# A second modulation in columns, three w_ada tiles summed by TensorE, and an end made by halves

**Profiler page.** One profiled execution on the slowest core, in us unless ns is written; L12 is line 12 of the kernel. 1 busy time (PEld: TensorE's weight loads), 2 busy tenths in 40 slices (PEclk: granted clock), 3 DMA queues, 4 the chain that ended last, 5 costly groups with the idle time before them and its releaser, 6 DMA issues.

```text
span 633.7 us, 5895 instructions; the slowest of 8 cores (628.2 to 633.7 us)
## 1 busy us (share of the span) xinstructions
PE 466.1 (74%) x1838; PEld 231.1 (36%) x1844; DVE 371.8 (59%) x989; ACT 169.5 (27%) x399; POOL 124.9 (20%) x139
## 2 busy tenths in 40 slices
PE   2468899998998656686767778768767667676774
PEld 0027655553554632242333334324322222222221
DVE  0059899986887865655545655555555554343443
ACT  1168542234524211311311311221131131111112
POOL 2000000000000332223322322233232323233200
PEclk9997999999999879898999988789888898889788
DMA  8993988496969899999999999999999999999991
GB/s 234 341 312 103 311 287 231 158 293 235 337 221 315 319 302 337 345 338 337 328 336 344 339 342 340 322 344 335 342 337 343 335 341 338 330 344 336 340 337 39
DMA packets 30433, 192.46 MB, mean 304 GB/s; under 512 B 3329, under 2 KB 3585, under 8 KB 9793
## 3 DMA queue, kind: packets, MB, share of 16 engines
q0 software_dynamic: 18432, 134.23, 62.5%
q1 hardware_dynamic: 11970, 57.86, 27.8%
HBM read 191.55 MB, written 0.52 MB: 303 GB/s over the span
## 4 chain that ended last, share of the span: by engine, by line
DMA 58%; DVE 17%; PE 13%; issue 6%; ACT 2%; SPq 2%; POOL 1%; DVEq 0%
DMA wide_reg<-in_peer_uv,idx 23%; DMA ada_reg<-in_peer_uv,idx 19%; DMA macc<-in_peer_uv,idx 9%; PE ps L786 8%; DMA wide_reg<-in_w_in_t 5%; DVE conv_reg L1138 5%; DVE macc L1124 4%; PE ps L577 2%; DMA ada_reg<-in_w_ada 2%; DVE wide_reg L1065 2%; DVE wide_reg L1087 1%; PE ps L673 1%; ACT conv_reg L986 1%; SPq L469 1%; SPq L477 1%
## 5 line engine op out<-in xcount | busy, mean ns | idle before, releaser
L1435 DVE CUSTOM_DVE_ANT_0 wide_reg<-wide_reg,ps 128x1024 f32<-128x1024 f32 x63 | 76.9, 1221 | 94.9 <-DMA wide_reg<-in_peer_uv,idx 94.9
L1041 POOL DMA_INDIRECT ada_reg<-in_peer_uv,idx x52 | 48.9, 941 | 320.7 <-DVE idx L1375 210.8
L1435 DVE CUSTOM_DVE_ANT_0 wide_reg<-ada_reg,ps 128x1024 f32<-128x1024 f32 x52 | 63.5, 1221 | 76.8 <-DMA ada_reg<-in_peer_uv,idx 76.8
L786 PE MATMUL ps<-wide_reg 128*128 128x512 f32 x132 | 67.2, 653 | 19.0 <-ACT wide_reg L986 19.0
L786 PE MATMUL ps<-ada_reg,conv_reg 128*128 128x512 f32 x112 | 58.7, 673 | 29.8 <-ACT conv_reg L986 29.8
L1041 POOL DMA_INDIRECT wide_reg<-in_peer_uv,idx x63 | 59.4, 944 | 104.8 <-PE ps L786 103.3
L786 PE MATMUL ps<-wide_reg,conv_reg 128*128 128x512 f32 x120 | 60.7, 649 | 18.7 <-ACT conv_reg L986 18.7
L786 PE MATMUL ps<-ada_reg,wide_reg 128*128 128x512 f32 x96 | 50.9, 678 | 21.4 <-ACT wide_reg L986 21.4
L577 PE MATMUL ps<-wide_reg 128*128 128x158 bf16 (+2 forms) x480 | 57.1, 282 | 6.1 <-DVE wide_reg L1087 4.2
L992 ACT ACTIVATE conv_reg<-conv_reg 128x2 f32<-128x2 f32 x64 | 13.0, 203 | 144.4 <-DVE conv_reg L1435 144.4
L786 PEld LDWEIGHTS ps<-wide_reg 128*128 128x128 f32 x132 | 27.0, 211 | 60.1 <-issue 31.2
(11 more groups left out here) (186 smaller groups left out, 547.5 us busy)
## 6 DMA issues: line engine op xcount, KB each, us to landing
ada_reg<-in_w_ada SPq DMA_DIRECT2D x20, 1024.0 KB, 8.8
wide_reg<-in_w_in_t SPq DMA_DIRECT2D x20, 512.0 KB, 6.7
wide_reg<-in_w_out SPq DMA_DIRECT2D x4, 1024.0 KB, 13.6
qkv_reg<-in_wq_t SPq DMA_DIRECT2D x4, 1024.0 KB, 25.4
slab_reg<-in_xs SPq DMA_DIRECT2D x6, 512.0 KB, 22.6
qkv_reg<-in_w_ada SPq DMA_DIRECT2D x3, 1024.0 KB, 21.9
slab_reg<-in_wq_t SPq DMA_DIRECT2D x3, 1024.0 KB, 17.1
slab_reg<-in_bias SPq DMA_DIRECT2D x5, 288.0 KB, 7.4
```

What stands on the lines that cost most here:

```text
L786: last = nc.tensor.matmul(bank(F_BANKS + h), diag[n % DIAGS], uv_buf[n % PAIR_BUFS][:, D + h * HALF:D + (h + 1) * HALF], start=(n == 0), s ...
L1041: pool.indirect_dma_start(uv_buf[n % PAIR_BUFS], None, io["peer_uv"], bass.IndirectOffsetOnAxis(ap=idx[:, n:n + 1], axis=0)).then_inc(uv_i ...
L1435: nc.vector.tensor_tensor_reduce(prod, uv_buf[n % PAIR_BUFS][:, 0:D], banks(Y_BANKS), 1.0, 0.0, ALU.mult, ALU.add, dots[:, n:n + 1]).then_ ...
```

**Old kernel.**

| | us |
|---|---|
| time, median of 3 (lowest to highest) | 635.67 (635.27 to 639.32) |
| the profiled execution, its own time | 635.52 |
| its span on the slowest core | 633.7 |
| TensorE matmul, VectorE, ScalarE, GpSimd busy | 466.1, 371.8, 169.5, 124.9 |
| last value tile of the attention, 24 matmuls | 150.21 to 155.58 |
| VectorE takes y, after its last row sums | 193.58 |
| first gather issued | 215.74 |
| last 16 matmuls into f begin | 619.46 |

**Reference program.**

```python
mod_lat = silu(c) @ w_ada + b_ada
sh1, sc1, gt1, sh2, sc2, gt2 = split(mod_lat, 6)
h = rms_norm(x, g_pre_mix) * (1 + sc1) + sh1
y = token_mixer(h, ...)            # conv | attention, then w_out
x = x + gt1 * rms_norm(y, g_post_mix)
h = rms_norm(x, g_pre_ffn) * (1 + sc2) + sh2
# PEER, for each token and head:
#   q = h @ w_q; scores on 2 x 128 keys; top 16 of the pairs -> idx, g = softmax(top)
#   f += g * gelu(h . u_emb[idx]) * v_emb[idx]
out = x + gt2 * rms_norm(f, g_post_ffn)
```

**Change tried.** The rows of `w_ada` are put in another order, so that the two gates come first and shift and scale of the second modulation last. VectorE sums 13 tiles instead of 16; the last three are multiplied by TensorE, in four groups of 32 columns, on top of the column sums of `macc`, and the result is transposed, so that shift and scale lie along the partitions. The tokens are only normalised as rows (`xn`), transposed, and modulated on the way out of PSUM, four blocks by ScalarE and four by VectorE. The token-major `h2` that the dots need is transposed back from `h2T` behind the first key scores. The gate of the end is made later. The last value tile (64 keys) is made as two halves of 256 columns side by side. VectorE sums the four channel tiles before the two LayerNorm means, which are then one matmul each. Two query weights are loaded earlier and one 512 KB load is gone. The first head's scores are searched in PSUM. The weights of a pair are made right behind its last dot, the last two picks are single, and the root mean square of f and the output are made by halves.

```diff
         prod = wide.take(D)
         ada_reg.again()
         PAIR_BUFS = 10
-        uv_buf = [ada_reg.take(2 * D) for _ in range(4)] + [macc[:, 0:2, :].rearrange("p a n -> p (a n)")]
+        uv_buf = [ada_reg.take(2 * D) for _ in range(4)] + [macc[:, 2:4, :].rearrange("p a n -> p (a n)")]
         uv_buf += [wide.take(2 * D) for _ in range(4)] + [first_pair]
+        col_rows = uv_buf[5][:, 0:HALF]
         conv_reg.again()
         qh = conv_reg.take(2, P)
...
         S_BANKS = [3, 5]
-        GATE_BANKS = [4, 5, 6, 0, 1]
+        GATE_BANKS = [4, 5, 5, 6]
+        ROW_BANK = 6
+        COL_BANK = 7
         PT_BANKS = 0
         O_BANK = 7
         Y_BANKS = 2
-        H2T_BANKS = 0
+        H2T_BANKS = 2
         F_BANKS = 5
         Q_BANKS = [0, 1]
...
@@ -447,11 +459,27 @@
         MODS_BEFORE_CENTRED = 2
         NADA = 2 * KD
         EARLY = KD + 1
-        MODB = 8
+        ROW_SUMS = NADA - 3
+        h2T_by_act = range(KD // 2)
+        h2T_by_dve = range(KD // 2, KD)
         BATCH = 2
-        BATCHES = NPICK // BATCH
+        BATCHES = NPICK // BATCH + 1
+        def picks(b):
+            if b >= BATCHES - 2:
+                return range(NPICK - BATCHES + b, NPICK - BATCHES + b + 1)
+            return range(b * BATCH, (b + 1) * BATCH)
+        last_picks = {picks(b)[-1]: b for b in range(BATCHES)}
         PER_HEAD = TOPK // BATCH
+        V_HALF = D_NA // 2
+        def last_rows(u):
+            return slice(0, KEY_ROWS[-1]) if u < HEADS // 2 else slice(HD, HD + KEY_ROWS[-1])
...
+            def load_query_weights(h):
+                sp.dma_start(wq[h], io["wq_t"][h]).then_inc(wq_in[h], 16)
+            load_query_weights(0)
             for m in range(EARLY + ADAS, NADA):
                 load_mod(m)
-            sp.dma_start(wq[0], io["wq_t"][0]).then_inc(wq_in[0], 16)
+                if m == NADA - 2:
+                    load_query_weights(1)
...
+            def mean_of(c0, signal):
+                nc.tensor.matmul(bank(LN_BANK)[:, c0:c0 + OWN], mean_w[:], conv_sq[:, 0, :], start=True,
+                                 stop=True).then_inc(signal, 1)
...
                 project(number[("k", c, 0)], 2, i, KEY_HALF)
             def project_v(t):
                 cols = slice(t * P, t * P + KEY_ROWS[t])
+                if t == TT - 1:
+                    n = number[("v", t, 0)]
+                    wait_read(pe, last_in_bank(n))
+                    for i, (a, b, k) in enumerate([(a, b, k) for a, b in PARTS for k in range(KD)]):
+                        for side in range(2):
+                            last = nc.tensor.matmul(bank(bank_of[n])[HD * side:HD * side + HD, 0:V_HALF], hp[:, k, b, cols],
+                                                    wv_part[:, k, a, V_HALF * side:V_HALF * (side + 1)], start=(i == 0),
+                                                    stop=(i == len(PARTS) * KD - 1))
+                    last.then_inc(piece_mm, 1)
+                    return
                 make(number[("v", t, 0)], [(hp[:, k, b, cols], wv_part[:, k, a]) for a, b in PARTS for k in range(KD)])
...
                                  start=True, stop=True).then_inc(gate_mm, 1)
+            def second_columns():
+                pe.wait_ge(biased, HEADS)
+                pe.wait_ge(macc_done, ROW_SUMS)
+                for j in range(4):
+                    nc.tensor.matmul(bank(ROW_BANK)[32 * j:32 * j + 32, :], ones[:, 0:32],
+                                     macc[:, 2 + j // 2, (j % 2) * HALF:(j % 2 + 1) * HALF], start=True, stop=False)
+                for m in range(ROW_SUMS, NADA):
+                    pe.wait_ge(ada_in[m % ADAS], 16 * (m // ADAS + 1))
+                    for j in range(4):
+                        last = nc.tensor.matmul(bank(ROW_BANK)[32 * j:32 * j + 32, :], silu_c[:, m % KD, :],
+                                                ada[:, m % ADAS, j * HALF:(j + 1) * HALF], start=False, stop=(m == NADA - 1))
+                last.then_inc(col_mm, 1)
+                pe.wait_ge(col_out, 1)
+                pe.wait_ge(att_done, PAIRS)
+                for c in range(4):
+                    last = nc.tensor.transpose(bank(COL_BANK)[:, c * P:(c + 1) * P], col_rows[:, c * P:(c + 1) * P], ident[:])
+                last.then_inc(cols_turned, 1)
...
                 for h in range(NH):
                     last = mix(k, h)
             last.then_inc(y_mm, 1)
-            for m in range(NH, MODB):
-                gate_rows(m)
+            second_columns()
             for half in range(2):
-                pe.wait_ge(h2_done, half + 1)
+                pe.wait_ge(xn2_done, half + 1)
                 for k in range(half * KD // 2, (half + 1) * KD // 2):
-                    last = nc.tensor.transpose(banks(H2T_BANKS)[:, k * P:(k + 1) * P], h2[:, k * P:(k + 1) * P], ident[:])
-                last.then_inc(h2T_mm, 1)
+                    last = nc.tensor.transpose(banks(H2T_BANKS)[:, k * P:(k + 1) * P], xn[:, k * P:(k + 1) * P], ident[:])
+                last.then_inc(xn2_turned, 1)
+            def tokens_of_h2():
+                for k in range(KD):
+                    last = nc.tensor.transpose(banks(Y_BANKS)[:, k * P:(k + 1) * P], h2T[:, k, :], ident[:])
+                last.then_inc(h2_ps_done, 1)
             def queries(h):
...
                 for s in range(2):
                     if h >= 1:
                         pe.wait_ge(q_out, 2 * h + s - 1)
                     for k in range(KD):
-                        if h == 0 and s == 0 and k == KD // 2:
-                            pe.wait_ge(h2T_dve, 1)
+                        if h == 0 and s == 0 and k in h2T_by_act:
+                            pe.wait_ge(h2T_act, h2T_by_act.index(k) + 1)
+                        if h == 0 and s == 0 and k in h2T_by_dve:
+                            pe.wait_ge(h2T_dve, h2T_by_dve.index(k) + 1)
                         last = nc.tensor.matmul(bank(Q_BANKS[s])[:, 0:P], wq[h][:, s, k * P:(k + 1) * P],
                                                 h2T[:, k, :], start=(k == 0), stop=(k == KD - 1))
                     last.then_inc(q_mm, 1)
...
                     if n == 0:
-                        wait_row_read(MODB - 1)
+                        pe.wait_ge(gate_read, 4)
                     for h in range(NH):
                         last = nc.tensor.matmul(bank(F_BANKS + h), diag[n % DIAGS],
                                                 uv_buf[n % PAIR_BUFS][:, D + h * HALF:D + (h + 1) * HALF], start=(n == 0),
                                                 stop=(n == NPICK - 1))
+                        if n == NPICK - 1 and h == 0:
+                            last.then_inc(f_half, 1)
                     last.then_inc(f_mm, 1)
             for h in range(3):
                 queries(h)
                 key_scores(h)
+                if h == 0:
+                    tokens_of_h2()
+                    for m in range(2, 4):
+                        gate_rows(m)
             for b in range(BATCHES):
                 h, part = divmod(b, PER_HEAD)
                 if part == 0 and h + 3 < PH:
...
+                cols = slice(half * HALF, (half + 1) * HALF)
+                act.wait_ge(x2_done, half + 1)
+                nc.scalar.activation(prod[:, cols], x_own[:, cols], ACT.Square, accum_out=total).then_inc(x2_ssq, 1)
+            act.wait_ge(x2_ssq, 2)
+            act.wait_ge(x2_ms, 1)
+            nc.scalar.activation(std[:, TT + 1:TT + 2], x2_rest[:, 0:1], ACT.Sqrt, bias=x2_rest[:, 1:2],
                                  scale=1.0 / D).then_inc(x2_std, 1)
-            nc.scalar.activation(spare[:, 1:2], eps[:], ACT.Exp)
-            act.wait_ge(h2T_mm, 1)
-            nc.scalar.copy(h2T[:, 0:KD // 2].rearrange("p k n -> p (k n)"), bank(H2T_BANKS)).then_inc(h2T_act, 1)
+            act.wait_ge(cols_done, 2)
+            for i in h2T_by_act:
+                act.wait_ge(xn2_turned, i // (KD // 2) + 1)
+                nc.scalar.activation(h2T[:, i, :], banks(H2T_BANKS)[:, i * P:(i + 1) * P], ACT.Identity,
+                                     bias=shift2[:, i:i + 1], scale=scale2[:, i:i + 1]).then_inc(h2T_act, 1)
             def copy_queries(h):
...
+                cols = slice(picks(b)[0], picks(b)[-1] + 1)
+                act.wait_ge(dot_done, picks(b)[-1] + 1)
                 nc.scalar.activation(gelu[:, cols], dots[:, cols], ACT.Gelu_apprx_tanh).then_inc(gelu_done, 1)
             copy_queries(0)
-            copy_scores(0)
-            nc.scalar.copy(banks(Y_BANKS), h2).then_inc(h2_ps_done, 1)
+            nc.scalar.activation(spare[:, 1:2], eps[:], ACT.Exp)
             exps(0)
             copy_queries(1)
             copy_scores(1)
...
             diagonals(BATCHES - 1)
             nc.scalar.activation(spare[:, 2:3], eps[:], ACT.Sqrt)
+            act.wait_ge(f_half, 1)
+            nc.scalar.activation(prod[:, 0:HALF], bank(F_BANKS), ACT.Square, accum_out=ssq[:, TT + 2:TT + 3]).then_inc(f_ssq, 1)
             act.wait_ge(f_mm, NPICK)
```

(127 more changed lines are left out.)

127 lines of the change are left out of this document (49 added, 78 removed).

**Predicted.** Gathers of about 3.12 us each were taken to set the pace, so only the two ends could move: the start net about zero, give or take 1.5 us, the end 3.6 us saved; 635.7 - 3.6 = 632.0 us, range 629.2 to 634.8.

**Outcome.** The edit saved 1.1% of the run time.

| | before | after |
|---|---|---|
| time, median (lowest to highest), us | 636.73 (635.27 to 639.32) | 629.51 (628.82 to 630.0) |
| runs | 4 | 4 |
| the profiled execution, its own time | 635.52 | 630.0 |
| span of its slowest core | 633.7 (core 2) | 628.2 (core 5) |

The ratio is 0.989, with a 95% interval of 0.9864 to 0.9916: the changed kernel is faster by 1.1%, some 7.2 us by the medians. The prediction was 632.0 us with a range of 629.2 to 634.8.

What follows compares the result with a forecast made beforehand.

Steps and rivals of the forecast that it cites:

- The gathers set the pace: From 240 to 618 us: gathers at about 3.12 us each bound the kernel, DMA engines 0.99 busy; nothing makes a gather smaller.
- The end: After the last product: TensorE's last records end near 624.2 us, the gated sums at 627.5 against 631.0; 3.6 us saved.
- y itself: Ahead of the queries: channel sums cost VectorE about 1.0 us, the last value tile (5.37 us) saves perhaps 2.2.
- the two sums over channels: On VectorE, ahead of y: the channel sums cost about 1.0 us.
- Query weights that are loaded earlier bring nothing by themselves: Ahead of the gathers: transfers fade out at 217 us, DMA share 0.12, so loading two earlier brings nothing by itself.
- The scores searched in PSUM: Between queries and first gather: scores read from PSUM give 0.4 us back.
- The way from y to the queries: Before the first gather: queries begin some 10.5 us after y instead of 9.0, 1.5 us worse.
- the 16 products of 32 columns: On TensorE behind y: about 7 us, sized from 4 products (8 records) that took 1.93 us.

**Why the prediction was right, with one term of the sum far off.**

The changed kernel took 629.5 us where 632.0 was forecast (the sum, 635.7 less 3.6, is 632.1), inside the range of 629.2 to 634.8 by 0.3 us. The gain was 7.2 us where 3.7 was forecast, and a gain of over 1% (it is 1.1%, interval 0.8 to 1.4) had been given a chance of 0.14. Part of the difference is the kernel before: 635.7 us was its time in the forecast and 636.7 us its median in the comparison. That the range held is in part luck, since one term missed by over 3 us. The time is the start of the 128 gathers, a stretch that the DMA engines set, and what follows the last of them.

- **The gathers set the pace, and nothing in the change touches them: right.** From the first gather to the last product both kernels take the same time, 404.7 and 404.6 us in the mean of the 8 cores, at a DMA share of 0.99.
- **The end: right, 3.6 us forecast, 3.25 measured.** Two things make it. TensorE no longer has the pair before the last still to add when the last product is done, since each pair's weights are made at once and the last two picks are single. And squares and sums go by halves. With the end alone put back as it was the kernel took 641.2 us against 638.4, and the way from the last product to the end 12.8 us against 9.1. The two were put back together, so what each is worth was not measured. On two of the 8 cores of the changed kernel this way takes 10.3 us, on the other six 8.4 to 8.6; on one of the slow two the granted clock was 0.69 while TensorE added the last rows, where a core of the six had 1.00. These two cores account for the 0.35 us that the end fell short.
- **y itself, 1.2 us earlier forecast, 1.6 measured: right.** The halves of the last value tile side by side took 2.81 us instead of 5.37, and from the tile's end to y both kernels take 36.9 to 37.0 us; with the tile made as before y came 2.4 us later. But the tile began 0.9 us later than before (149.0 against 148.1 us in the mean). The forecast had put 1.0 us on the two sums over channels, of 0.42 and 0.29 us each twice on VectorE ahead of the attention; that they are the cause wasn't tried.
- **Query weights that are loaded earlier bring nothing by themselves: right.** Loaded late again the kernel took 638.9 us against 638.4, and the first gather was issued 21.8 us behind y against 21.5; the loads fill 4 us in which the DMA engines otherwise stand still.
- **The scores searched in PSUM, 0.4 us forecast, about 0.25 measured: right.** From the first query matmul to the first search it took 4.63 us on five cores of the kernel before and 4.38 to 4.39 us on seven of the changed one. The mean fell by 0.56 us because three cores of the kernel before, and one of the changed kernel, ran the queries partly at a granted clock of 0.50, and took 5.4 to 6.0 us and 4.85 us. It wasn't tried alone.
- **The way from y to the queries, 1.5 us longer forecast, 1.7 us shorter measured: this is the step that failed.** The mechanism, that the shift and scale must pass TensorE, a copy and a transpose behind y, was right; the term for the 16 products of 32 columns was sized at 7 us and measured at 3.64 us (190.52 to 194.16 us on core 5), and that is nearly the whole miss: 10.5 less 3.4 is 7.1, and 7.3 us was read on that core. With the same products ordered so that neighbours lie in one group of columns the 32 records took 8.8 us and the kernel 643.4 us, 5.0 us more.

Why 7 us: the size was taken from the same form of product at the start of the kernel, where 8 records take 1.93 us. That row was the wrong one. The changed kernel has both, and these are the windows of the two stretches on core 5, from:to, length, busy of PE (TensorE's matmuls), PEld (its weight loads), DVE (VectorE), ACT (ScalarE) and POOL (GpSimd), PEclk (granted clock), DMA share, GB/s:

```profile
28.00:31.00 3.00, 1.94 (x8) 0.20 (x8) 0.00 (x0) 0.69 (x1) 0.00 (x0) 1.00 1.03 360
190.50:194.20 3.70, 3.66 (x33) 0.94 (x32) 2.99 (x6) 2.42 (x8) 0.00 (x0) 1.00 1.04 370
```

the timeline of the first of them:

```profile
29.00 1.94 PE L577 MATMUL ps<-qkv_reg,silu_c 128*32 128x512 f32 x8 [1.87 <-DMA qkv_reg<-in_w_ada]
```

and the records of the two lines of code (duration in ns, least/median/most):

```profile
L577 PE MATMUL ps<-qkv_reg,silu_c x24: 1059/1061/1062, 25.2 to 33.9; 128*32 128x512 f32 x24
...
L688 PE MATMUL ps<-ada_reg,silu_c x24: 592/592/592, 191.4 to 193.6; 128*32 128x512 f32 x24
```

A record takes 1.06 us at the start and 0.59 us behind y, although PEclk stands at 1.00 in both windows. In the first that is no reading: the clock records of this core's trace begin at 45.06 us (at 41.4 us or later on every core of every run), and where there is none the column shows 1.00. The lengths tell the level. Four transposes of 128 columns, which took 0.66 us behind y at a recorded 1.00 (2.4 GHz) and 1.11 us at a recorded 0.50 (1.2 GHz) in the kernel with all 16 tiles summed on VectorE, took this at the start:

```profile
39.67 1.11 PE L583 MATMUL ps<-ident_sb,conv_reg 128*128 128x128 f32 x4 [0.83 <-ACT conv_reg L913]
```

So the row for the size came from a stretch at the lower level, and the products behind y ran at the upper one. At the start TensorE worked 1.94 us and then waited 1.87 to 2.23 us for the next tile, over and over; behind y it came out of 7.13 us of matmuls without a gap. A wait as such doesn't do it: with all 16 tiles summed on VectorE, 8 records behind 1.72 us of idleness, ahead of which TensorE had worked for 7 us, took 0.59 to 0.62 us each. That the waits at the start are the cause is likely and wasn't tried. The Trainium skill, page "TensorE: Matmul & The Clock Gate", section "Seeing it yourself", warns that on trn2 the clock events of a trace have been seen to be unreliable. Here they agree with the lengths of the records where there are any (1.11 us at 0.50, 0.66 us at 1.00).

The main causes of the measured 7.2 us are thus two of nearly equal size: the first gather goes out 3.75 us earlier (210.33 instead of 214.08 us), and the end behind the last product is 3.25 us shorter. Of the first, the value tile gives about 2.5 us, of which 0.9 is lost again because it begins later. The three row sums moved from VectorE to TensorE give 2.2 us between y and the queries (7.37 us against 9.55 with all 16 tiles summed on VectorE, and 638.4 us against 640.8 in all). With all sums on VectorE it takes y 1.4 us later; the rest goes with a granted clock of 0.50 for the transposes behind y, on all 8 cores, where TensorE had been idle for 3.02 us. So the three sums also keep TensorE running. The scores searched in PSUM give about 0.25 us, and fewer cores at the lower clock ahead of the search some 0.3, which may be chance: of the six kernels with 0.8 to 0.9 us of idleness there (the changed kernel twice among them), 12 of 48 cores fell, and 3 of 8 of the kernel before. About 0.5 us is lost again between y and the queries: with all 16 tiles summed on VectorE the changed kernel takes 9.55 us there, where the kernel before took 9.10. The move pays because TensorE runs four products of 32 columns at once: 32 records 0.43 us apart would be 13.8 us (an estimate from the spacing within one group), and took 3.64, a factor of 3.8. The Trainium skill, page "TensorE: Matmul & The Clock Gate", section "Part 3: Packing small matmuls — row/col tiling", states 2.38 times for three tiles of 32 columns; the trace agrees in kind, with 3.8 for four.

**What to carry to other kernels.**

Size an operation from a row of the same form that was taken under the same conditions: compare the length of one record and what the engine did before, and make sure that the granted clock shown there is a record and not the want of one. Where a chain hangs on a few row vectors, products of 32 columns in neighbouring groups cost TensorE about a quarter if consecutive instructions change the group (3.64 us here, and 8.8 us group by group). Work that is moved to an engine can also keep that engine's clock up: count what it does to the steps behind it. And around a stretch that a transfer sets, look at its two ends: what the engine behind still has queued when the last row lands, and what stands between the last input and the first request.

**What the runs showed that was not expected.**

- The same form of matmul took 1.06 us in one stretch and 0.59 us in another of the same execution, with 1.00 shown as the granted clock of both; the first has no clock record.
- With the three sums back on VectorE, all 8 cores fell to a granted clock of 0.50 behind y, where one of the changed kernel did. Of the 3.0 us that this kernel loses between y and the first search, some 1.6 go with it.
- Products of one group of columns, issued one after another, still overlapped with the next group's, four records beside four: 8.8 us for 32 records that start 0.43 us apart within a group.
- The whole experiment series ran 1% slower for every kernel, with gathers at 333 GB/s instead of 338; differences between kernels of the series stayed usable to about 1 us, but absolute times of the two series can't be mixed.
- The DMA engines stand still for 4 us around the issue of the first gather (212 to 216 us on one core, which issued it at 213.41 us). Filling the gap with 2 MB of loads cost 0.5 us by the medians, within the spread, and leaving it empty gained nothing that could be read.
